# Prompt attention: the first group of the next pair's transposes moves ahead of a pair's values products

## What was changed

TensorE's order alone is changed. A pair's first group of transposes is issued after the scores that precede the values products of the pair before it, and ahead of those products. Pair 0 and pair 5 (after the pair at which the keys' bias uses the two banks) keep all their groups at their own place. Amounts of work, waits of the other engines and buffers stay.

```diff
+            def transposed(p, j):
+                h2, k0, k1 = groups[p][j]
+                gid = gsum[p] + j
+                if k0 == 0:
+                    pe.wait_ge(p_scaled, 2 * p + h2 + 1)
+                if gid >= 2:
+                    taken_through(pe, gid - 1)
+                for k in range(k0, k1):
+                    t = pe.transpose(PS[:, 4 + gid % 2, (k - k0) * P:(k - k0 + 1) * P],
+                                     PB[(2 * p + h2) % 6][:, k * P:(k + 1) * P], ident[:, :])
+                t.then_inc(pT_psum, 1)
+
...
-                for j, (h2, k0, k1) in enumerate(groups[p]):
-                    gid = gsum[p] + j
-                    if k0 == 0:
-                        pe.wait_ge(p_scaled, 2 * p + h2 + 1)
-                    if gid >= 2:
-                        taken_through(pe, gid - 1)
-                    for k in range(k0, k1):
-                        t = pe.transpose(PS[:, 4 + gid % 2, (k - k0) * P:(k - k0 + 1) * P],
-                                         PB[(2 * p + h2) % 6][:, k * P:(k + 1) * P], ident[:, :])
-                    t.then_inc(pT_psum, 1)
+                for j in range(0 if p in (0, KEY_BIAS_AT + 1) else 1, len(groups[p])):
+                    transposed(p, j)
                 if p + 3 < NP:
                     scores(p + 3)
+                if p + 1 < NP and p != KEY_BIAS_AT:
+                    transposed(p + 1, 0)
                 taken_through(pe, gsum[p + 1])
```

## The program it belongs to

```python
def attn_prompt(q, k, v, rel_bias):
    return dilated_mixture([dilated_branch_prompt(q, k, v, rel_bias, w, d) for w, d in DILATED_PATTERNS])

def dilated_branch_prompt(q, k, v, rel_bias, window, dilation):
...
    s = jnp.einsum('brnqhe,brnkhe->brnhqk', qb, kk, preferred_element_type=jnp.float32) * E ** -0.5
...
    s = jnp.where(valid[None, None, :, None], s + bias, NEG_BIG)
    m = jnp.max(s, axis=-1, keepdims=True)
    p = jnp.exp(s - m)
    l = jnp.sum(p, axis=-1, keepdims=True)
    o = jnp.einsum('brnhqk,brnkhe->brnqhe', p, vv.astype(jnp.float32)) / jnp.transpose(l, (0, 1, 2, 4, 3, 5))
```

## The kernel as it stood

| | |
|---|---|
| time, median of 3 runs | 1589.98 us (1588.78 to 1592.96) |
| profiled execution, own time | 1589.96 us |
| its span | 1587.9 us |
| TensorE (PE) busy | 1515.7 us, 95% of the span |
| VectorE (DVE) busy | 873.3 us, 55% |
| ScalarE (ACT) busy | 477.8 us, 30% |
| share of PE in the chain that ended last | 86% |

### Profiler output for the unedited kernel

One profiled execution on the slowest core, in us unless ns is written; L12 is line 12 of the kernel. 1 busy time (PEld: TensorE's weight loads), 2 busy tenths in 40 slices (PEclk: granted clock), 3 DMA queues, 4 the chain that ended last, 5 costly groups with the idle time before them and its releaser, 6 DMA issues.

```text
span 1587.9 us, 25267 instructions
## 1 busy us (share of the span) xinstructions
PE 1515.7 (95%) x10418; PEld 1331.1 (84%) x10418; DVE 873.3 (55%) x1534; ACT 477.8 (30%) x940; POOL 206.1 (13%) x298
## 2 busy tenths in 40 slices
PE   6989999999998888978999999999999999999997
PEld 5989989999996666837778998888999888999986
DVE  6864564668744777527455444444444444444446
ACT  6343222223213666413233221112221211222123
POOL 2112213778310000004000000000000000000000
PEclk9999999999999999988999999999999999999999
DMA  7412105511118411883103111110111111111102
GB/s 215 157 40 57 28 11 101 87 62 52 51 31 325 175 54 42 294 323 107 32 1 110 42 53 54 54 54 27 40 41 54 54 54 49 32 40 40 54 1 109
DMA packets 104114, 127.27 MB, mean 80 GB/s; under 512 B 26434, under 2 KB 78470, under 8 KB 102978
## 3 DMA queue, kind: packets, MB, share of 16 engines
q1 hardware_dynamic: 101938, 120.95, 24.4%
q0 software_dynamic: 2064, 4.72, 0.8%
HBM read 111.39 MB, written 18.98 MB: 82 GB/s over the span
## 4 chain that ended last, share of the span: by engine, by line
PE 86%; DVE 7%; ACT 2%; issue 2%; DMA 1%; SPq 1%; POOL 0%; DVEq 0%; ACTq 0%
PE PS L332 21%; PE PS L334 21%; PE PS L333 21%; PE PS L1595 2%; PE PS L1616 2%; PE PS L2133 2%; PE PS L2134 2%; PE PS L2135 2%; PE PS L1635 2%; PE PS L1440 2%; PE PS L1824 2%; PE PS L342 1%; PE PS L1834 1%; DVE R_as L1381 1%; DVE R_am L1379 1%
## 5 line engine op out<-in xcount | busy, mean ns | idle before, releaser
L2435 DVE TENSOR_TENSOR R_x<-R_x,PS 128x512 f32<-128x512 f32 (+1 forms) x272 | 181.9, 671 | 123.7 <-PE PS L334 118.0
L332 PE MATMUL PS<-x_high,R_up 128*128 128x352 f32 x768 | 249.6, 325 | 0.2 <-DVE R_upos L2425 0.2
L334 PE MATMUL PS<-x_high,R_up 128*128 128x352 f32 x768 | 247.6, 322 | 0.0
L333 PE MATMUL PS<-x_low,R_up 128*128 128x352 f32 x768 | 246.8, 321 | 0.0
L2381 ACT ACTIVATE R_usq<-R_upos 128x352 f32<-128x352 f32 x96 | 47.8, 498 | 551.9 <-issue 365.1
L332 PE MATMUL PS<-R_down,R_u 128*128 128x512 f32 x512 | 202.3, 395 | 0.8 <-DVE R_u L2415 0.8
L334 PE MATMUL PS<-R_down,R_u 128*128 128x512 f32 x512 | 201.6, 394 | 0.0
L333 PE MATMUL PS<-R_down,R_u 128*128 128x512 f32 x512 | 201.1, 393 | 0.0
L2425 DVE TENSOR_SCALAR R_upos<-PS 128x352 f32<-128x352 f32 x96 | 50.3, 525 | 247.4 <-PE PS L334 242.7
L332 PEld LDWEIGHTS PS<-x_high,R_up 128*128 128x128 f32 x768 | 144.1, 188 | 6.6 <-issue 6.6
L333 PEld LDWEIGHTS PS<-x_low,R_up 128*128 128x128 f32 x768 | 144.7, 188 | 0.0
(11 more groups left out here) (373 smaller groups left out, 2657.0 us busy)
## 6 DMA issues: line engine op xcount, KB each, us to landing
R_raw<-in_w_down SPq DMA_DIRECT2D x32, 512.0 KB, 4.4
R_stage<-in_w_up SPq DMA_DIRECT2D x30, 512.0 KB, 3.7
R_wstage<-in_w_in SPq DMA_DIRECT2D x28, 512.0 KB, 4.2
R_cache<-in_cache_attn_v SPq DMA_DIRECT2D x56, 256.0 KB, 8.1
R_cache<-in_cache_attn_k SPq DMA_DIRECT2D x8, 1024.0 KB, 9.3
R_cache<-in_cache_attn_k SPq DMA_DIRECT2D x24, 256.0 KB, 6.4
bias_by_distance_copies<-bias_by_distance POOLq DMA_DIRECT2D x1, 4608.0 KB, 27.9
queries_and_keys<-R_spill SPq DMA_DIRECT2D x24, 176.0 KB, 2.1
```

Of the source, the lines that this page charges most:

```text
L332: pe.matmul(out, ll, rh, start=(k == 0), stop=False)
L333: pe.matmul(out, lh, rl_, start=False, stop=False)
L334: mm = pe.matmul(out, lh, rh, start=False, stop=(k == n - 1))
L2435: dve.tensor_tensor(part, part, PS[:, 4 + j % 4, 0:w], ALU.add).then_inc(d_taken, 1)
```

## A guess before measuring

TensorE was taken as nearest its limit, busy 123.18 of the stage's 143.00 us. Filled waits -3.5, earlier copies -1 and four-group losses +3.5 gave about -1 of 1590: 1589 us, range 1584.5 to 1593.5.

## Timing with the edit

The edit hardly moved the run time (+0.27%).

The changed kernel took 1593.85 us in the median of 8 runs (1592.71 to 1597.21), beside 1588.84 us of the kernel before in 8 runs (1587.70 to 1592.96): ratio 1.0027, with a 95% interval of 1.0017 to 1.0037. The first measurement has the change slower by a fraction of a percent; the second does not tell it from no change. In neither is it faster. (A ratio here is not that of the two medians, which lie 5.0 us apart in the first measurement and 2.6 in the second.)

A forecast was written before the change was run, and what follows sets the result against it.

The forecast's parts named there:

- That moved transposes cost 0.4 us, and that pairs of two groups come out even: Prompt attention, TensorE: up to four transposes moved ahead of values products cost about 0.4 us; two-group pairs neither gain nor lose.
- That waits ahead of the products are filled, 3.5 us: Ahead of values products: moved transposes fill TensorE's wait for VectorE's copy of the last group, about -3.5 us summed.
- That the copy of the first group starts 0.3 us earlier, and a four-group pair loses 0.1 to 0.2 us, 0.4 behind transposes of keys: ScalarE's earlier copy frees the third group's bank, -1 us; twelve to fourteen four-group pairs without a filled wait lose 3.5.
- That pushed products delay the scores and VectorE's biases, and the time is 1596 us: At changes of heads: later products delay next scores and VectorE's long biases; 0.2 us in all 32 pairs gives 1596 us.

## Looking back

### Why the prediction was wrong

The forecast was 1589 us, about 1 us faster, within 0.3% with chance 0.71, range 1584.5 to 1593.5. The first measurement, 1593.85 us, lies just above the range, and the sum behind the forecast had the wrong sign: the stage that was meant to gain 1 us lost 1.9. The 1.9 us alone, on top of the 1588.84 us of before, would lie inside the range; what carried the time out of it is the part that the stage does not explain (below).

**The main cause.** In prompt attention, from the products of the fifth pair to the last ones, TensorE's time is 112.34 us before and 114.26 us after (112.34 and 114.24 in a second trace of each). Before it is 97.63 us of work and 14.71 us of idle time; after, 101.20 and 13.06. The same matmuls thus take 3.57 us more, and idle time falls by only 1.65: net 1.92 us slower. Both halves are shown. The first is a price for splitting: with only the first groups of four-group pairs moved, busy time rose by 1.83 us, with only those of two-group pairs by 1.73, together 3.56, about 0.14 us for each of the 26 groups moved in this stretch. The second is a wait that stayed: the moved group's copy still may not start before the products are done. When a second buffer for the transposed blocks let ScalarE copy it ahead of them, idle time fell from 13.06 to 5.78 us, and the stretch took 106.91 us; with the buffer alone, in the order of before, it took 112.67.

**That moved transposes cost 0.4 us, and that pairs of two groups come out even: the step that failed.** The prediction took 0.4 us, the difference between the durations of runs of eight and of four transposes, as the whole cost of moving four, and put the cost of splitting a pair of two groups at nothing. That leaves out what a run costs once. In the timeline four moved transposes hold up the products 0.59 us; four more in one run add 0.44 (in the trace of before eight take 1.03 from their start, 561.38, to the next run's). A run of n costs about 0.15 + 0.11 n us by these two rows, so every pair whose run is cut in two pays about 0.15 us, two-group pairs too. Where only the groups of two-group pairs were moved, the stretch grew by 0.61 us and did not come out even.

**That waits ahead of the products are filled, 3.5 us: right, but idle time grew in front of the transposes.** In the second traces TensorE's idle time before the products fell from 4.7 to 0.1 us (the last products' own wait, on the edge of the stretch, apart). Ten such waits ended 0.10 us behind VectorE's copy of the last group, as the prediction had it; without the last three pairs eight pairs had one, together 3.0 us (the prediction said seven, and 2.7). Idle time before the transposes rose from 6.8 to 10.0 us. The profile puts 3.5 us of this down to VectorE's division by the sum of the exponentials (L1711). The times say otherwise: in all 17 waits of the change, as in all 14 of before, the transposes start 0.10 us behind the end of one of ScalarE's copies of a group. In one that the profile puts down to the division, that ends at 638.80 us, the copy at 639.09, and the transposes start at 639.19:

```profile
638.25 0.55 DVE L1711 TENSOR_SCALAR R_att<-R_att,rl 128x640 f32<-128x640 f32 x1
638.50 0.59 ACT L1675 ACTIVATE R_pt<-PS 128x512 f32<-128x512 f32 x1
...
639.19 0.85 PE L1609 MATMUL PS<-ident,R_att 128*128 128x128 f32 x6 [0.53 <-DVE R_att L1711]
```

Of the 10.0 us, about 8.9 stand before the third groups of the 14 four-group pairs (6.9 before): they wait for the copy of the first group, with fewer transposes to cover it. The other 1.2 us are three waits of moved groups themselves for their bank, which the prediction did not see: ScalarE must have copied the group two before.

**That the copy of the first group starts 0.3 us earlier, and a four-group pair loses 0.1 to 0.2 us, 0.4 behind transposes of keys: right in kind.** The third group starts 0.98 us behind the products where it was 1.39. Set against products pushed back by 0.59 us, a pair without a wait ahead of its products loses 0.18, as forecast. Behind transposes of keys the third group starts 1.88 us behind the products against 1.87, so nothing comes back there. With the four-group pairs alone moved the stretch grew by 1.07 us, 0.08 a pair on the mean of 14, the waits that were filled counted in.

**That pushed products delay the scores and VectorE's biases, and the time is 1596 us: named as the strongest way to the other side, not what happened.** TensorE's waits for VectorE's maxima did not grow (2.5 us before, 2.1 after).

**What the stage does not explain.** The first measurement showed 4.3 us (1588.84 times 0.0027, interval 2.7 to 5.9; the medians lie 5.0 apart), the stage 1.9 to 2.2. In the first pair of traces the first scores start 4.0 us later with the change, though nothing ahead of them differs. Part of that is the granted clock between 400 and 497 us, on the same code. Windows of the change's trace, then of a second trace of the same kernel (clock third from the end):

```profile
400.00:497.00 97.00, 93.90 (x866) 91.09 (x865) 50.26 (x69) 16.39 (x37) 19.17 (x34) 0.96 0.29 98
```

```profile
400.00:497.00 97.00, 93.89 (x878) 91.15 (x877) 50.69 (x70) 16.77 (x38) 19.17 (x34) 0.98 0.29 98
```

In the kernel before it is 1.00 in that window of both traces. Over 29 runs of before, time falls by 1.3 us for each 0.001 of mean clock; the first 8 runs of the change had a mean of 0.9824, those 29 runs 0.9845, which alone would be 2.7 us. When the change was measured once more, where the medians of the clock were 0.9845 (change) and 0.984 (before), the ratio was 1.0007. That the rest of the first ratio was the clock of those runs is argued from these numbers, not shown run by run: the clocks of the 8 runs of before beside them are not on record, but for one (0.986). The forecast's range was set around the stage alone, and left too little for this.

### What to carry to other kernels

Count what a run of matmuls costs once before cutting it in two to fill a wait: here 0.14 us for every cut, 3.6 us in all, against 1.65 us of idle time that went. A moved run must fill more than its own cut costs. Ask also what the moved work itself waits for, and whether its consumer may start any sooner; if the consumer still waits for the old event, much of the idle time only changes its place (here 4.6 us went before the products and 3.2 us came before the transposes). Where a wait has several conditions, check by the times which one ended last before taking the profile's word for it. And compare a stage by its own busy and idle time, which repeated to 0.02 us here, when the whole time spreads over 12.6 us with the clock.

### What the runs showed of the hardware that was not expected

A change of kind on TensorE (here between transposes and scores or products) leaves a gap that a wait already met, within a run of transposes, does not. Eight transposes in two groups, with such waits between them, take 1.03 us to the next start, and two separate runs of four 0.59 us each. In the change's timeline the weight loads (PEld) stand idle 0.17 us at the head of a run:

```profile
595.51 0.64 PEld L1641 LDWEIGHTS PS<-R_pt,R_va 128*64 128x64 f32 x12 [0.17 <-issue]
...
596.32 0.31 PEld L1609 LDWEIGHTS PS<-ident,R_pb 128*128 128x128 f32 x3 [0.17 <-issue]
```

The Trainium skill, in "TensorE: Matmul & The Clock Gate", section "Step-by-step: what each phase is for", says that TensorE pulls weight loads ahead of matmuls in flight, where their row groups do not conflict or the load goes to the background weight buffer, so that the next tile's weights load while this one runs. Within a run the trace agrees (transposes follow each other by 0.11 us while one lasts 0.27); at the heads of the runs above the loads stand idle 0.17 us first. What in the change of kind holds the load back, the operands or the wait that stands there, was not tried.

The time of one and the same program moves with the mean granted clock of the execution: of 29 runs the fastest took 1585.46 us at 0.989, the slowest 1598.10 us at 0.980.
